# A two-layer encoder trunk: the projections of the later tiles spread between the expert rows, the second tile routed in two halves, lists 4 to 7 scored ahead, and places found by xor and minimum

### What is the reference?

```python
def peer_ffn(h, w_q, sub_keys, u_tab, v_tab):
    ...
    qry = (hf @ w_q).reshape(t, PEER_HEADS, 2, PEER_DK // 2)
    sc = jnp.einsum('thcd,hcnd->thcn', qry, sub_keys, preferred_element_type=jnp.float32)
    s1, i1 = lax.top_k(sc[:, :, 0], PEER_TOPK)
    s2, i2 = lax.top_k(sc[:, :, 1], PEER_TOPK)
    cand = (s1[..., :, None] + s2[..., None, :]).reshape(t, PEER_HEADS, PEER_TOPK * PEER_TOPK)
    cidx = (i1[..., :, None] * PEER_KEYS + i2[..., None, :]).reshape(t, PEER_HEADS, PEER_TOPK * PEER_TOPK)
    best, sel = lax.top_k(cand, PEER_TOPK)
    eidx = jnp.take_along_axis(cidx, sel, axis=-1)
    gate = jax.nn.softmax(best, axis=-1)
    ...
        u = jnp.take(u_tab, ec, axis=0)
        a = jax.nn.gelu(jnp.einsum('chkd,cd->chk', u, xc), approximate=False)
        wgt = gc.astype(a.dtype) * a
        vv = jnp.take(v_tab, ec, axis=0)
        return jnp.einsum('chk,chkd->cd', wgt, vv)
    ...

def reference(...):
    for l in range(DEPTH):
        h = rms_norm(x, g_mix[l])
        z = h @ w_in[l]
        ...
        x = x + y @ w_out[l]
        x = x + peer_ffn(rms_norm(x, g_ffn[l]), peer_w_q[l], peer_sub_keys[l], peer_u[l], peer_v[l])
    return rms_norm(x, g_final)
```

### Which lines change?

Four things change in the expert stage. Blocks 4 and 5 of the output projection, done before the first row until now, join blocks 6 and 7 between rows 1 to 31 of the first tile, two matmul steps after every odd row, and the norms, transposes and query projection of tiles 1 to 3 move to later rows (the queries from rows 22 to 85 to rows 43 to 106); the rows that VectorE adds move with them. The second tile's routing is cut in two halves of four heads, steps at rows 78 to 95 of the first tile, and at odd rows from row 111 of it to row 17 of the next. In the first tile the scores of lists 4 to 7 are computed before the last first-tile queries, and their best 16 are found before the first dot product. The place of a picked sum in its two lists is turned into an index by xor and minimum over integers instead of a float comparison, product and sum. The routing of the third and fourth tiles starts 16 rows later. The score order of a later tile is turned by four lists, which only permutes its heads.

```diff
 QB = HC // NQ0
-ROUTES = NT + 1
 EARLY = QB // 2
+HALF = PH // 2
+ROUTES, SCORES = NT + 2, NT + 3
+ROUTE_OF = {0: 0, EARLY * TOPK: 1, SLOTS: 2, SLOTS + HALF * TOPK: 3, 2 * SLOTS: 4, 3 * SLOTS: 5}
+QRY_AT = 43
 
 
...
@@ -71,7 +74,7 @@
 
 def on_dve(n):
 
-    return 24 <= n < 96 and n % 3 == 0
+    return 42 <= n < 114 and n % 3 == 0
 
 
 DVE_ROWS = [sum(on_dve(k) for k in range(n + 1)) for n in range(ROWS)]
...
@@ -93,8 +96,8 @@
 
 
 OUT_STEPS = [("out", 0), ("out", 1), ("hT2", 0), ("hT2", 1), ("out", 2), ("q0", 0), ("q0T", 0), ("q0", 1), ("q0", 2),
-             ("q0T", 1), ("q0", 3), ("q0T", 2), ("out", 3), ("q0T", 3), ("out", 4), ("out", 5), ("hT2", 2), ("hT2", 3),
-             ("out", 6), ("out", 7), ("hT2", 4), ("hT2", 5), ("hT2", 6), ("hT2", 7)]
+             ("q0T", 1), ("q0", 3), ("q0T", 2), ("out", 3), ("q0T", 3), ("out", 4), ("hT2", 2), ("hT2", 3), ("out", 5),
+             ("out", 6), ("hT2", 4), ("hT2", 5), ("out", 7), ("hT2", 6), ("hT2", 7)]
 
 
...
@@ -445,10 +446,8 @@
 
                 for n in range(ROWS):
                     t, s = n // SLOTS, n % SLOTS
-                    if s == 0:
-                        pool.wait_ge(idx_ready, l * ROUTES + (t + 2 if t else 1))
-                    if n == EARLY * TOPK:
-                        pool.wait_ge(idx_ready, l * ROUTES + 2)
+                    if n in ROUTE_OF:
+                        pool.wait_ge(idx_ready, l * ROUTES + ROUTE_OF[n] + 1)
                     if ROW_BEFORE[n] is not None:
                         worked_off(pool, l, ROW_BEFORE[n])
                     nc.gpsimd.indirect_dma_start(
...
@@ -630,12 +629,12 @@
                     if k1 == KD:
                         ins.then_inc(psum_full, 1)
 
-                def key_scores(lists, src, last=True):
+                def key_scores(lists, src, turned=0):
 
                     for a in lists:
-                        ins = nc.tensor.matmul(SC[:, a, :], src[:, a, :], SUBK[:, a, :], start=True, stop=True)
-                    if last:
-                        ins.then_inc(sc_full, 1)
+                        ins = nc.tensor.matmul(SC[:, (a + turned) % HC, :], src[:, a, :], SUBK[:, a, :],
+                                               start=True, stop=True)
+                    ins.then_inc(sc_full, 1)
 
                 def first_queries(i):
 
@@ -667,35 +666,37 @@
                     if part == 3:
                         ins.then_inc(psum_full, 1)
 
-                def next_scores(t, part):
-
-                    if part == 0:
-                        pe.wait_ge(sc_used, l * ROUTES + t + 1)
-                        if t == 1:
-                            freed(pe, l, ("qry", HC - 2))
-                            freed(pe, l, ("qry", HC - 1))
-                    key_scores(range(4 * part, 4 * part + 4), QRY[:, :, t * P:(t + 1) * P], part == 3)
+                def next_scores(t, n, first, last):
+
+                    pe.wait_ge(sc_used, l * SCORES + max(2, n - 1 if n < 5 else n))
+                    if t == 1:
+                        freed(pe, l, ("qry", last - 2))
+                        freed(pe, l, ("qry", last - 1))
+                    key_scores([(i + HC - QB) % HC for i in range(first, last)], QRY[:, :, t * P:(t + 1) * P], QB)
 
                 def after_row(t, s):
 
                     if t == 0:
-                        if s == 2:
+                        if s < 32 and s % 2:
+                            k = s // 2 % 4 * 2
+                            out_part(4 + s // 8, k, k + 2)
+                        elif s == 8:
                             norm_turned("hT2", 1, NT + 2)
-                        elif 3 <= s < 11:
-                            out_part(6 + (s - 3) // 4, 2 * ((s - 3) % 4), 2 * ((s - 3) % 4) + 2)
-                        elif s == 12:
+                        elif s == 24:
                             norm_turned("hT2", 2, NT + 3)
-                        elif s == 20:
+                        elif s == 40:
                             norm_turned("hT2", 3, NT + 4)
-                        elif 22 <= s < 86:
-                            if s == 22:
+                        if QRY_AT <= s < QRY_AT + 4 * HC:
+                            if s == QRY_AT:
                                 freed(pe, l, ("hT2", 2 * NT - 2))
                                 freed(pe, l, ("hT2", 2 * NT - 1))
-                            queries_part((s - 22) // 4, (s - 22) % 4)
-                        elif 88 <= s < 92:
-                            next_scores(1, s - 88)
-                    elif t + 1 < NT and 2 <= s < 6:
-                        next_scores(t + 1, s - 2)
+                            queries_part((s - QRY_AT) // 4, (s - QRY_AT) % 4)
+                        if s == QRY_AT + 2 * HC + 1:
+                            next_scores(1, 3, 0, HC // 2)
+                        elif s == QRY_AT + 4 * HC + 1:
+                            next_scores(1, 4, HC // 2, HC)
+                    elif t + 1 < NT and s == 20:
+                        next_scores(t + 1, t + 4, 0, HC)
 
                 pe.wait_ge(ld_wo, (l + 1) * 16)
                 for k in group_blocks(2):
@@ -723,15 +724,16 @@
                 first_queries(1)
                 first_queries(2)
                 first_queries_turned(1)
+                freed(pe, l, ("out", 1))
+                freed(pe, l, ("q0T", 1))
+                key_scores(range(QB, 2 * QB), QST)
                 first_queries(3)
                 first_queries_turned(2)
                 out_part(3, 4, KD)
                 first_queries_turned(3)
                 freed(pe, l, ("out", 3))
                 freed(pe, l, ("q0T", 3))
-                key_scores(range(QB, HC), QST)
-                for i in (4, 5):
-                    out_part(i, 0, KD)
+                key_scores(range(2 * QB, HC), QST)
                 for t in range(NT):
                     pe.wait_ge(v_taken, l * NT + max(0, t - 1))
                     if t == 1:
...
                     if t == 0:
                         if s == 0:
                             root(l, ROOT_2 + 1, 1, 1)
-                        elif s == 3:
+                        elif s == 9:
                             norm_out("hT2", 1)
-                        elif s == 7:
+                        elif s == 19:
                             freed(act, l, ("out", 5))
                             squares(2)
-                        elif s == 8:
+                        elif s == 20:
                             root(l, ROOT_2 + 2, 1, 2)
-                        elif s == 13:
+                        elif s == 22:
+                            exponents(1, EARLY, PH)
+                        elif s == 25:
                             norm_out("hT2", 2)
-                        elif s == 14:
+                        elif s == 35:
                             freed(act, l, ("out", 7))
                             freed(act, l, ("q0T", NQ0 - 1))
                             squares(3)
-                        elif s == 15:
+                        elif s == 36:
                             root(l, ROOT_2 + 3, 1, 3)
-                        elif s == 21:
+                        elif s == 41:
                             norm_out("hT2", 3)
-                        elif s == 25:
-                            exponents(1, EARLY, PH)
-                        elif 26 <= s < 90 and s % 4 == 2:
-                            query_out((s - 26) // 4)
-                        elif s == 116:
-                            exponents(2)
-                    elif t + 1 < NT and s == 96:
-                        exponents(t + 2)
+                        if QRY_AT + 4 <= s < QRY_AT + 4 + 4 * HC and (s - QRY_AT) % 4 == 0:
+                            query_out((s - QRY_AT - 4) // 4)
+                        elif s == 96:
+                            exponents(2, 0, HALF)
+                    elif t == 1 and s == 20:
+                        exponents(3, HALF, PH)
+                    elif t + 1 < NT and s == 104:
+                        exponents(t + 3)
 
                 second_norm(0)
                 norm_out("hT2", 0)
...
@@ -1226,16 +1226,9 @@
                 second_norm(0)
 
 
-                def route_steps(t, h0=0, h1=PH):
-
-
-                    lists, heads, hs = range(2 * h0, 2 * h1), range(h0, h1), slice(h0, h1)
-                    halves = (slice(0, 8), slice(8, 16))
-                    sums = SUMS.rearrange("p h (a b) -> p h a b", a=TOPK)[:, hs]
-                    s12 = S12.rearrange("p (h c) k -> p h c k", c=2)[:, hs]
-                    i12 = I12F.rearrange("p (h c) k -> p h c k", c=2)[:, hs]
-                    full4 = [P, h1 - h0, TOPK, TOPK]
-                    full3 = [P, h1 - h0, TOPK]
+                def find_steps(h0=0, h1=PH):
+
+                    lists = range(2 * h0, 2 * h1)
 
                     def list_max():
                         for a in lists:
@@ -1258,11 +1251,24 @@
                         for a in lists:
```

(156 more changed lines are left out.)

### What does the profiler show before the change?

The page is one execution under the profiler, slowest core; times in us unless marked ns, Lnnn a source line. Parts: engine busy times, 40 slices in busy tenths (PEclk is TensorE's granted clock), DMA queues, the critical chain, the costliest instruction groups (busy, mean ns, idle before and its releaser), DMA issues.

```text
span 3471.6 us, 27972 instructions
## 1 busy us (share of the span) xinstructions
PE 2843.3 (82%) x7720; PEld 1267.0 (36%) x7720; DVE 2041.5 (59%) x4494; ACT 1216.9 (35%) x3704; POOL 1160.0 (33%) x1047
## 2 busy tenths in 40 slices
PE   7899988778778877777798998896777777777776
PEld 3476444323223322222245764442332233222222
DVE  1463775777755865444414647668686567655444
ACT  1254343233333333333312533332333433333333
POOL 1100244344543453333311003443444434433332
PEclk9999999899999999999999999997999999999999
DMA  4210599889999999999922116998999999999997
GB/s 171 79 49 31 201 404 419 341 343 421 421 421 421 420 421 421 421 421 421 382 110 79 49 37 256 413 415 310 378 421 421 421 421 419 421 422 421 421 421 314
DMA packets 166280, 1145.98 MB, mean 330 GB/s; under 512 B 21360, under 2 KB 21872, under 8 KB 33520
## 3 DMA queue, kind: packets, MB, share of 16 engines
q0 software_dynamic: 147456, 1073.81, 75.4%
q1 hardware_dynamic: 18672, 70.40, 5.3%
HBM read 1142.03 MB, written 2.10 MB: 330 GB/s over the span
## 4 chain that ended last, share of the span: by engine, by line
DMA 46%; PE 31%; DVE 14%; ACT 4%; issue 2%; DVEq 1%; SPq 1%; POOL 1%; ACTq 0%; POOLq 0%
DMA WB<-in_peer_uv_dram,SH 23%; DMA HT<-in_peer_uv_dram,SH 15%; PE BK L746 12%; PE BK L494 5%; DMA QK<-in_peer_uv_dram,SH 5%; DVE WB L1418 3%; PE BK L590 3%; DMA SH<-in_peer_uv_dram,SH 3%; PE BK L569 3%; PE BK L628 2%; PE BK L646 2%; ACT SH L951 1%; DVE HT L1418 1%; PE BK L577 1%; ACT SH L945 1%
## 5 line engine op out<-in xcount | busy, mean ns | idle before, releaser
L746 PE MATMUL BK<-WB,SH 128*128 128x512 f32 x2032 | 1026.8, 637 | 317.0 <-ACT SH L951 316.1
L454 POOL DMA_INDIRECT WB<-in_peer_uv_dram,SH x556 | 599.2, 1078 | 1448.5 <-PE BK L746 773.9
L1418 DVE CUSTOM_DVE_ANT_0 WB<-WB,H 128x1024 f32<-128x1024 f32 x556 | 676.3, 1222 | 453.1 <-DMA WB<-in_peer_uv_dram,SH 453.0
L939 ACT ACTIVATE SH<-SH 128x1 f32<-128x1 f32 x1024 | 207.5, 203 | 1607.5 <-DVE SH L1418 1606.9
L746 PEld LDWEIGHTS BK<-WB,SH 128*128 128x128 f32 x2032 | 370.3, 197 | 941.9 <-ACT SH L951 638.0
L746 PE MATMUL BK<-HT,SH 128*128 128x512 f32 x768 | 376.3, 614 | 83.0 <-ACT SH L951 80.2
L951 ACT ACTIVATE SH<-ID,SH 128x128 f32<-128x128 f32 x976 | 391.7, 401 | 31.9
L1418 DVE CUSTOM_DVE_ANT_0 HT<-HT,H 128x1024 f32<-128x1024 f32 x192 | 235.3, 1226 | 223.6 <-DMA HT<-in_peer_uv_dram,SH 223.6
L746 PE MATMUL BK<-SH 128*128 128x512 f32 x552 | 276.8, 625 | 81.3 <-ACT SH L951 81.3
L945 ACT ACTIVATE SH<-SH 128x1 f32<-128x1 f32 x1024 | 301.5, 294 | 33.9
L746 PE MATMUL BK<-QK,SH 128*128 128x512 f32 x552 | 272.5, 617 | 49.8 <-ACT SH L951 49.5
(11 more groups left out here) (152 smaller groups left out, 2499.1 us busy)
## 6 DMA issues: line engine op xcount, KB each, us to landing
WB<-in_w_q_dram SPq DMA_DIRECT2D x56, 512.0 KB, 7.7
WB<-in_w_in_dram SPq DMA_DIRECT2D x8, 1952.0 KB, 9.5
WB<-in_peer_uv_dram,SH POOLq DMA_INDIRECT x556, 14.7
QRY<-in_w_out_dram SPq DMA_DIRECT2D x2, 4096.0 KB, 12.8
QRY<-in_masks_dram SPq DMA_DIRECT2D x4, 1024.0 KB, 16.6
HT<-in_peer_uv_dram,SH POOLq DMA_INDIRECT x192, 15.3
SH<-in_peer_uv_dram,SH POOLq DMA_INDIRECT x138, 15.3
QK<-in_peer_uv_dram,SH POOLq DMA_INDIRECT x138, 15.3
```

Of the source, the lines that this page charges most:

```text
L454: nc.gpsimd.indirect_dma_start(out=RING[RING_AT[n]], out_offset=None, in_=table, in_offset=bass.IndirectOffsetOnAxis(ap=IDX[t % 2][:, s:s ...
L746: ins = nc.tensor.matmul(YV[t % 2][:, b, :], DIAG[:, PE_ROWS[n] % NDIAG, :], RING[RING_AT[n]][:, D + b * 512:D + (b + 1) * 512], start=(s ...
L939: nc.scalar.activation(AGELU[:, s:s + 1], ADOT[:, s:s + 1], ACT.Gelu).then_inc(gelu_done, 1)
L1418: v.tensor_tensor_reduce(out=u, in0=u, in1=H[:, t, :], scale=1.0, scalar=0.0, op0=ALU.mult, op1=ALU.add, accum_out=ADOT[:, s:s + 1])\
```

### How long did it take before?

| what | us or share |
|---|---|
| median of 3 runs | 3475.5 (3473.97 to 3478.01) |
| profiled execution | 3473.44, its span 3471.6 |
| PE busy | 2843.3 (82%) |
| VectorE busy | 2041.5 (59%) |
| ScalarE busy | 1216.9 (35%) |
| GpSimd busy | 1160.0 (33%) |

### Did it help?

Change in run time: -1.6%.

The changed kernel takes 3420.07 us (median of 4 runs, 3412.38 to 3421.87), before it 3475.4 us (3473.97 to 3478.01). The ratio is 0.9836, 95% interval 0.9819 to 0.9853: 55 us less by the medians.

A forecast was written before the change was run, and what follows sets the result against it. The prediction took the gathers at 421 GB/s to bound most of the expert stage. Routing and start, 2 x (19 + 10) = 58 us, less a few us for waits for scores, gave 3420 us, 8 times in 10 between 3397 and 3444.

The forecast's parts named there:

- What bounds the kernel: Most of the expert stage: the gathers at 421 GB/s are the limit, and bytes not moved then are moved later.
- The start, forecast at 10 us per layer: First rows of each layer: spreading output projection blocks and shedding about 10 us of VectorE work gains 10 us, not 13.7.
- The second tile's routing, forecast at 18 to 20 us per layer: Second tile's routing rows: 28.5 us lost before, 10 us left in the first half, nothing at the second.
- Less a few us for the waits for scores: Deduction of a few us from the summed 58 us gain, for waits for scores, giving 3420 us.
- The way to the slower side: Rows 0 to 106: full TensorE falls behind the gathers, the ring stands still twice, 3490 us; chance of slower 0.03.
- The sum: Whole kernel: 2 x (19 + 10) = 58 us gained from routing and start over both layers.

### Why the total was right and its two terms were not

**The cause of the gain.** The main cause is TensorE's order of work at the start of each expert stage. With the late blocks of the output projection, the transposes of the second norm and the pieces of VectorE and ScalarE that go with them put back as they were, all else as changed, the kernel took 3451.0 us against the changed kernel's 3420.1: 31 of the 55 us. In that run the 32nd gather of a layer came 109.9 us after the first one, as before the change (110.3 us), and not 94.5 us. No run moved VectorE's and ScalarE's pieces apart from TensorE's order. With the places of picked sums found by float comparison again the kernel took 3429.6 us, 9.5 us more than as changed. With lists 4 to 7 no longer scored and searched ahead it took 3425.5 us, but its runs (3417.1 to 3433.0 us) overlap those of the changed kernel (3412.4 to 3421.9 us), so these 5 us are not clear of the noise. What is left of the 55 us, about 10, is put down to the split routing and the later rows of the queries; that remainder is a difference which takes the parts to add up, and no run had the routing in one piece with all else as changed.

**What bounds the kernel: right.** The forecast said that the gathers at 421 GB/s bound the stage, and that lost bytes are not made up. A layer was 25.1 and 25.0 us ahead at gather 128, and 25.4 and 25.2 us at gather 511, 383 rows later.

**The start, forecast at 10 us per layer: too small.** At gather 12 a layer was 18.6 us ahead and at gather 32 still 15.8 (14.9 in the second layer). The step that missed reads: "The blocks are spread out, not removed, so TensorE is nearly full through row 31; VectorE sheds about 10 us", and so "I take 10 us per layer, not 13.7". It priced the 13.7 us of matmuls of two blocks of the output projection before the first row, and VectorE's work, and missed the loop between two engines. Before, TensorE came out of these blocks, did three rows, and stood 7.4 us at transposes that waited for residuals (the additions of the blocks' results, which free their PSUM banks) at VectorE's rows 7 and 8; those stood behind gathers 6 and 7, which waited for the slots of rows 0 and 1. The loop showed in the trace of before as the second gap of GpSimd, 12.08 us. Then a piece of the other two blocks stood behind each of eight rows. With the two blocks alone put back before the first row, and the transposes left behind row 8, where they don't wait, the kernel took 3430.1 us; with the transposes and the other blocks at their old rows too, 3451.0 us, and gather 12 came 56.1 instead of 40.2 us after the first one. Of these 15.9 us TensorE stood 7.6 at the transposes; most of the rest, by estimate, is four pieces of the blocks at 1.72 us each. No run moved the transposes alone. The forecast also took VectorE for the limit after the first slot, from a window in which it was busy 19.37 of 20 us; TensorE was busy 19.47 us in the same window. VectorE's shed work counts only in the new order: there gather 32 of the first layer came 3.7 us later without the lists ahead and 2.2 us later with the float places, while with TensorE's start as before, and all that work still shed, next to nothing was gained at gather 32.

**The second tile's routing, forecast at 18 to 20 us per layer: too large.** From gather 32 to 128, which holds the routing and the moved queries, a layer gained 9.3 us (10.1 in the second). The forecast was 28.5 us lost before and 10 left. The first number was nearly right (33 us by the windows, from 600 to 760 us), the remainder was mis-sized: 18 us from 580 to 720 us. Two things show in it. VectorE stands 7.8 us at row 77 for the scores that TensorE makes after its row 76; before the change it stood 4.1 us at row 93.

```profile
599.89 0.15 DVE L971 COPY TICK<-LOFF 128x1 f32<-128x1 f32 x1 [7.84 <-PE BK L635]
```

Then VectorE is busy 19.3 and 19.2 of 20 us in two windows, as the first half's steps share 18 rows with dot products and six rows' additions. With those steps at every second row the kernel took 3410.6 us and a layer lost some 5 us less, under a third of these 18 us. No run moved the handover of the scores alone, so its price is not measured. About 4 us more than before were lost in the rows ahead of that (6.3 against 2.5 us by the windows from 440 to 580 us); in one window there, at 375 GB/s, TensorE is busy 20.00 of 20 us.

**"Less a few us for the waits for scores": right in kind.** The wait is there, 7.8 us long in the first layer, 3.7 us longer than before; what it costs the kernel is not measured.

**The way to the slower side: it did not come.** It had TensorE, full from row 0 to 106, fall behind the gathers, and the time at 3490 us. With half of the later tiles' query matmuls left out the kernel took 3413.4 us, 7 us less, and its runs overlap those of the changed kernel. The granted clock was lower in that run (0.91 against 0.98 in the rows with queries), and TensorE's busy time there fell by a tenth only; no run took the queries away whole.

**The sum** of 58 us, cut to 55, against 55 measured is in part luck, as two errors of opposite sign stand in it. For both layers together the start gave 30.7 us up to gather 32 where 20 were forecast, and the rows from 32 to 128 gave 19.4 where 38 were. That makes 50; 0.5 in the later rows and 2 outside the rows lead to the 52.6 us between the profiled executions. So more than half of the routing's shortfall was made up by the start's surplus, and the rest by the few us taken off and by small gains that the forecast did not have.

### What carries over to other kernels?

When a ring of buffers feeds several in-order engines, look for a piece of side work on the releasing engine that waits for a piece which another engine does several rows later: it can't end before those rows have arrived, and they can't arrive before the ring moves. Place such a pair so that the producer's row is not later than the consumer's. A distance below the ring's depth of six is not enough by itself: the transposes stood 4.2 us with the residual five rows later, and in the changed kernel still 3.6 us with three rows; with the residuals at rows 7 and 8 and the transposes after row 8 they did not stand.

Before calling a stretch bound by an engine because its rows are slow, add up all bytes that the DMA engines move in it. And compare the issue times of a numbered item (gather 12, 32, 128) on both sides: that shows what was gained, what was given back and where.

### What did the runs show of the hardware?

Integer passes cost VectorE what float ones do here: xor over 1536 elements took 1.76 us, as the float comparison before did, and the integer minimum 1.75 us, as the float sum did; xor over 1024 elements took 1.22 us. What VectorE saves is passes, and the type costs it nothing. The comparison and the sum before, from the chain of waits:

```profile
441.04 1.76 DVE SH L1288
...
454.45 1.75 DVE SH L1296
```

The xor and the minimum after, from the timeline:

```profile
422.84 1.76 DVE L1292 TENSOR_TENSOR SH<-SH 128x1536 uint32<-128x1536 uint32 x1
...
428.82 1.75 DVE L1296 TENSOR_REDUCE SH<-SH 128x96 f32<-128x1536 uint32 x1
...
641.20 1.22 DVE L1292 TENSOR_TENSOR SH<-SH 128x1024 uint32<-128x1024 uint32 x1
```

Taking work from TensorE did not lower its busy time in the same measure: over 100 us of rows with queries it was busy 86.5 us with 226 matmuls at a granted clock of 0.98 in the changed kernel, and 77.8 us with 172 at 0.91 with half of the query matmuls left out.
